# The second block's 24 conditioning tiles: from matmuls in the heads to VectorE beside the two feed-forwards

### Which function is being tuned?

```
# second block, c is (1, 1024), ada_w is (2, 1024, 6 * 1024)
cond = jax.nn.silu(c)
for l in range(DEPTH_2):
    mod = (cond @ ada_w[l] + ada_b[l])[:, None, :]
    sh_m, sc_m, g_m, sh_f, sc_f, g_f = jnp.split(mod, 6, axis=-1)
    ...
    h = x * (1.0 + sc_m) + sh_m
    if l % 2 == 0:
        y = even_mixer(h, ...)
    else:
        y = spatial_gating_mixer(h, ...)
    x = layer_norm(ALPHA * x + (1.0 + g_m) * y, ln_g[l, 0], ln_b[l, 0])
    h = x * (1.0 + sc_f) + sh_f
    if l % 2 == 0:
        y = swiglu(h, ffn_w_gate[e], ffn_w_up[e], ffn_w_down[e])
    else:
        y = moe_swiglu(h, ...)
    x = layer_norm(ALPHA * x + (1.0 + g_f) * y, ln_g[l, 1], ln_b[l, 1])
```

### Which lines change?

The second block's 24 tiles leave the stream plan and `condition()`; their weights stand at the end of the weight array. A new class `Side` brings 12 of them beside each feed-forward through two slots of its own. VectorE multiplies each of a tile's eight 512-column parts by that part's conditioning number of the partition and adds it to an accumulator, six such operations after each of the first 16 steps. TensorE adds over the partitions with 12 matmuls after step 18 (`add_rows`), ScalarE copies, TensorE turns the rows into columns with four narrow matmuls (`turn`), VectorE adds the bias. The feed-forward's up products rotate over three PSUM banks and not four. In the heads, eight tiles of the first block stay, one at the first step of each head. The conditioning vector of the second block is a column of its own (`cond2`), and one window is left.

```diff
@@ -135,7 +135,7 @@
 
 def stream_plan():
 
-    return (column_tiles(2 * D) + column_tiles(4 * D) + column_tiles(4 * D) + column_tiles(6 * D) * DEPTH_2 + column_tiles(D) + ffn_tiles(FFN)
+    return (column_tiles(2 * D) + column_tiles(4 * D) + column_tiles(4 * D) + column_tiles(D) + ffn_tiles(FFN)
             + column_tiles(D) + [3 * P * KT] + column_tiles(D) + ffn_tiles(FFN)
             + column_tiles(2 * D) + column_tiles(D))
 
@@ -339,12 +339,11 @@
                 nc.scalar.activation(buf[:, g], core.ps[:, g], ACT.Copy).then_inc(S["mod_rows_sb"].up(1), 1)
 
             act.wait_ge(early_landed, 16 * len(early))
-            act.wait_ge(*S["cleared"].at(3))
+            act.wait_ge(*S["cleared"].at(2))
             inputs = core.col("cond", KT, CONDS)
             nc.scalar.activation(cond[:, :, 0:CONDS], inputs, ACT.Silu).then_inc(S["silu_done"].up(1), 1)
-            for n, r in enumerate((0, CONDS - 1)):
-                at = (MOD_REST, STRIP)[n] - 1
-                nc.scalar.activation(windows[n][:, :, at:at + 1], inputs[:, :, r:r + 1], ACT.Silu).then_inc(S["silu_done"].up(1), 1)
+            nc.scalar.activation(window[:, :, MOD_REST - 1:MOD_REST], inputs[:, :, 0:1], ACT.Silu).then_inc(S["silu_done"].up(1), 1)
+            nc.scalar.activation(cond2, inputs[:, :, CONDS - 1], ACT.Silu).then_inc(S["silu_done"].up(1), 1)
             for g in range(NORM_TILES // 2):
                 copy(g)
             act.wait_ge(middle_landed, 16 * len(middle))
@@ -751,8 +750,8 @@
     READ, SOLVE, DS, QUERY = (slice(n * P, (n + 1) * P) for n in range(4))
     NL = len(LEVELS)
     LV = (1,) + LEVELS
-    TILES = MOD_REST + DEPTH_2 * MOD_TILES
-    assert TILES == STRIP
+    TILES = MOD_REST
+    assert TILES == HEADS
     order = ((0, 1, 2, 3), (1, 0, 3, 2))
     ZONE = 2 * CHUNKS * P
     HALF = P // 2
@@ -830,7 +829,7 @@
             def condition():
                 u = told[0]
                 told[0] += 1
-                window, at = (windows[0], MOD_REST - 1 - u) if u < MOD_REST else (windows[1], STRIP - 1 - u)
+                at = MOD_REST - 1 - u
                 tile = w.take(pe).rearrange("p (k c) -> p k c", k=KT)
                 for kk in range(KT):
                     j = kk % STREAMS
@@ -895,13 +894,11 @@
                         value_rows(h)
                     if i == 11:
                         attention_products(h)
-                    if i in (3, 8, 12):
+                    if i == 0:
                         condition()
 
             decays(0)
-            condition()
             products(0)
-            condition()
             pe.wait_ge(*S["rt_clear"].at(1))
             for h in range(HEADS):
                 pe.wait_ge(*S["masked"].at((NL + 1) * h + 1))
@@ -943,8 +940,6 @@
                     beside(h, 2 * n + 2)
             for i in range(11):
                 beside(HEADS, i)
-                if i in (0, 1, 3, 4, 6, 7):
-                    condition()
             assert told[0] == TILES
 
             pe.wait_ge(*S["mod_rows_sb"].at(1))
@@ -1197,17 +1192,87 @@
                 nc.vector.tensor_tensor(o, o, along(flat(f_sc.scale[:, 2 * m:2 * m + 2]), P), ALU.mult).then_inc(S["out_scaled"].up(1), 1)
             dve.wait_ge(*S["mod_columns"].at(1))
             sums = P_[:, 0:4 * STRIP].rearrange("p (j u) -> p u j", u=STRIP)
-            for dst, bias, first in ((mod, b_mod, 0), (mods[0], ada_b[:, 0:48], MOD_REST), (mods[1], ada_b[:, 48:96], MOD_REST + MOD_TILES)):
-                tiles = dst.shape[1] // 4
-                nc.vector.tensor_tensor(dst.rearrange("p (u j) o -> p u (j o)", j=4), sums[:, first:first + tiles],
-                                        bias.rearrange("p (u j) -> p u j", j=4), ALU.add).then_inc(S["mod_added"].up(1), 1)
+            nc.vector.tensor_tensor(mod.rearrange("p (u j) o -> p u (j o)", j=4), sums[:, 0:TILES],
+                                    b_mod.rearrange("p (u j) -> p u j", j=4), ALU.add).then_inc(S["mod_added"].up(1), 1)
             for m in range(HEADS // 2):
                 dve.wait_ge(*S["out_turned"].at(m + 1))
                 o = k[:, m]
                 nc.vector.tensor_tensor(o, ps[:, m], gate[:, 2 * m:2 * m + 2].rearrange("p h t -> p (h t)"), ALU.mult).then_inc(S["gated"].up(1), 1)
 
 
-def ffn(core, name, norm, rhs, plan, act_buf, finish, conv=None):
+class Side:
+
+
+    SLOTS = 2
+    STEPS = 6
+
+    def __init__(self, core, layer, cond, bias, mod):
+        self.core, self.cond, self.bias, self.mod = core, cond, bias, mod
+        self.first = len(core.w.plan) + EXPERTS * (GATE_UP_TILES + DOWN_TILES) + layer * MOD_TILES
+        self.slots, self.acc = core.take(self.SLOTS, KT, GROUP), core.take(MOD_TILES, GROUP)
+        self.rows, self.pick = core.take(GROUP), core.take(2 * STRIP)
+        self.loaded = [core.counted(s) for s in ("tri_g", "masked")]
+        self.S = {s: core.counted(shared) for s, shared in dict(
+            added="x_added", rows="mod_rows", rows_sb="mod_rows_sb", columns="mod_columns", done="mod_added",
+            chain="pool_chain", pick="rt_clear").items()}
+        self.ps = core.ps[:, 3]
+
+    def load(self, sp, u):
+        if u >= self.SLOTS:
+            sp.wait_ge(*self.S["added"].at(u - self.SLOTS + 1))
+        n = u % self.SLOTS
+        sp.dma_start(self.slots[:, n].rearrange("p k c -> p (k c)"), self.core.w.dram[self.first + u]).then_inc(self.loaded[n].up(16), 16)
+
+    def steps(self, dve, f):
+
+        for n in range(f * self.STEPS, min((f + 1) * self.STEPS, MOD_TILES * KT)):
+            u, k = divmod(n, KT)
+            acc, tile, c = self.acc[:, u], self.slots[:, u % self.SLOTS, k], self.cond[:, k:k + 1]
+            if k == 0:
+                dve.wait_ge(*self.loaded[u % self.SLOTS].at(16 * (u // self.SLOTS + 1)))
+                ins = self.core.nc.vector.tensor_scalar(acc, tile, c, None, ALU.mult)
+            else:
+                dve.wait_ge(*self.S["chain"].at((KT - 1) * u + k))
+                ins = self.core.nc.vector.scalar_tensor_tensor(acc, tile, c, acc, ALU.mult, ALU.add)
+            ins.then_inc(self.S["added" if k == KT - 1 else "chain"].up(1), 1)
+
+    def add_rows(self, pe):
+        pe.wait_ge(*self.S["added"].at(MOD_TILES))
+        pe.wait_ge(*self.S["pick"].at(2))
+        for u in range(MOD_TILES):
+            r, j = divmod(u, STREAMS)
+            mm = self.core.nc.tensor.matmul(self.ps[j * STRIP:(j + 1) * STRIP], self.pick[:, STRIP - 1 - r:2 * STRIP - 1 - r], self.acc[:, u],
+                                            start=(r == 0), stop=(r == MOD_TILES // STREAMS - 1))
+        mm.then_inc(self.S["rows"].up(1), 1)
+
+    def copy_rows(self, act):
+        act.wait_ge(*self.S["rows"].at(1))
+        self.core.nc.scalar.activation(self.rows, self.ps, ACT.Copy).then_inc(self.S["rows_sb"].up(1), 1)
+
+    def turn(self, pe):
+        pe.wait_ge(*self.S["rows_sb"].at(1))
+        ident = self.core.const("ident").rearrange("p (j r) -> p j r", j=STREAMS)[:, :, 0:MOD_TILES // STREAMS]
+        for b in range(GROUP // P):
+            mm = self.core.nc.tensor.matmul(self.ps[:, b * MOD_TILES:(b + 1) * MOD_TILES], self.rows[:, b * P:(b + 1) * P], ident, start=True, stop=True)
+        mm.then_inc(self.S["columns"].up(1), 1)
+
+    def clear(self, dve):
+        nc = self.core.nc
+        nc.vector.memset(self.pick, 0.0).then_inc(self.S["pick"].up(1), 1)
+        dve.wait_ge(*self.S["pick"].at(1))
+        nc.vector.memset(self.pick[:, STRIP - 1:STRIP], 1.0).then_inc(self.S["pick"].up(1), 1)
+
+    def write(self, dve):
+
+        dve.wait_ge(*self.S["columns"].at(1))
+        sums = self.ps[:, 0:GROUP // P * MOD_TILES].rearrange("p (b j r) -> p r j b", b=GROUP // P, j=STREAMS)
+        mod = self.mod.rearrange("p (r j b) o -> p r j (b o)", j=STREAMS, b=GROUP // P)
+        bias = self.bias.rearrange("p (r j b) -> p r j b", j=STREAMS, b=GROUP // P)
+        for r in range(MOD_TILES // STREAMS):
+            self.core.nc.vector.tensor_tensor(mod[:, r], sums[:, r], bias[:, r], ALU.add).then_inc(self.S["done"].up(1), 1)
+
+
+def ffn(core, name, norm, rhs, plan, act_buf, finish, side, conv=None):
 
 
 
@@ -1215,7 +1280,8 @@
     nc, w = core.nc, core.w
     S = {s: core.counted(s) for s in ("up_ready", "up_used", "gated", "act_ready", "act_used", "pad_zero", "padded", "conved", "chain")}
     tiles = sum(n for _, n in plan) // P
-    banks = 4
+    banks = 3
+    ROWS_AT, COPY_AT, TURN_AT = tiles - 4, tiles - 3, tiles - 2
 
     def acc(m):
         return core.ps[:, 4 + m // 2, (m % 2) * T:(m % 2 + 1) * T]
@@ -1223,7 +1289,11 @@
     with nc.Block(no_gpsimd_drain=True) as block:
         @block.sync
         def _(sp):
-            w.issue(sp, w.taken + 3 * len(plan) + RING)
+            start = w.taken
+            for u in range(MOD_TILES):
+                w.issue(sp, start + RING + 3 * u // 4)
+                side.load(sp, u)
+            w.issue(sp, start + 3 * len(plan) + RING)
 
         @block.tensor
         def _(pe):
@@ -1267,6 +1337,10 @@
```

(38 more changed lines are left out.)

### What does the profiler show before the change?

How to read it: one execution, slowest core, us unless ns; L and a number is a source line. 1 busy time by engine, 2 the same in 40 slices (tenths; PEclk the granted TensorE clock), 3 DMA queues, 4 the chain that set the end, 5 groups by cost and what they waited for, 6 DMA issues and landing times. The chain is left out here.

```text
span 2313.0 us, 28695 instructions
## 1 busy us (share of the span) xinstructions
PE 2082.2 (90%) x12434; PEld 1291.6 (56%) x12434; DVE 488.6 (21%) x1066; ACT 337.5 (15%) x741; POOL 217.3 (9%) x228
## 2 busy tenths in 40 slices
PE   5999799998999966899998878998999899989896
PEld 3745567666888844688887663333333333333433
DVE  1554355543111112210002230010100010001102
ACT  3312233321100012110002210000000000000001
POOL 0110766630000000000000000000000000000000
PEclk8999999998999976899999979999999999999998
DMA  9212555566224431223333009899899989998883
GB/s 399 76 73 99 193 197 197 192 249 260 109 110 164 154 145 73 73 78 141 147 133 139 1 28 428 359 424 428 350 403 424 428 350 402 424 428 376 346 373 154
DMA packets 40908, 550.85 MB, mean 238 GB/s; under 512 B 4560, under 2 KB 6736, under 8 KB 6992
## 3 DMA queue, kind: packets, MB, share of 16 engines
q1 hardware_dynamic: 40496, 545.97, 58.1%
q10 hardware_dynamic: 288, 3.05, 0.3%
HBM read 547.96 MB, written 1.05 MB: 237 GB/s over the span
## 5 line engine op out<-in xcount | busy, mean ns | idle before, releaser
L1240 PE MATMUL ps<-arena,ring 128*128 128x256 f32 x1408 | 316.0, 383 | 8.1 <-ACT arena L435 8.1
L1240 PEld LDWEIGHTS ps<-arena,ring 128*128 128x128 f32 x1408 | 269.8, 192 | 47.7 <-issue 8.8
L1990 PE MATMUL ps<-ring,arena 128*64 128x512 f32 (+1 forms) x608 | 245.5, 560 | 0.0
L1989 PE MATMUL ps<-ring,arena 128*64 128x512 f32 (+1 forms) x544 | 215.7, 553 | 23.1 <-DMA ring<-weights 22.4
L1989 PE MATMUL ps<-arena 128*64 128x512 f32 (+1 forms) x480 | 190.4, 553 | 10.4 <-DMA arena<-weights 7.4
L591 PE MATMUL ps<-arena,ring 128*128 128x256 f32 (+1 forms) x512 | 170.8, 490 | 0.0
L1990 PE MATMUL ps<-arena 128*64 128x512 f32 (+1 forms) x416 | 161.3, 543 | 0.0
L1253 PE MATMUL ps<-arena,ring 128*128 128x256 f32 x704 | 158.8, 378 | 0.0
L1989 PEld LDWEIGHTS ps<-ring,arena 128*64 128x64 f32 x544 | 74.4, 140 | 145.8 <-issue 135.6
L496 PE MATMUL ps<-arena,ring 128*128 128x256 f32 x640 | 144.9, 389 | 9.2 <-ACT arena L435 4.1
L2023 PE MATMUL ps<-ring,arena 128*64 128x512 f32 (+1 forms) x688 | 138.2, 600 | 7.0 <-DMA ring<-weights 4.1
(11 more groups left out here) (311 smaller groups left out, 2267.1 us busy)
## 6 DMA issues: line engine op xcount, KB each, us to landing
ring<-weights SPq DMA_DIRECT2D x178, 2048.0 KB, 12.3
arena<-weights SPq DMA_DIRECT2D x76, 2048.0 KB, 20.1
ring<-weights SPq DMA_DIRECT2D x6, 1024.0 KB, 5.2
arena<-tokens SPq DMA_DIRECT2D x1, 2048.0 KB, 19.4
arena<-consts ACTq DMA_DIRECT2D x1, 1572.0 KB, 13.0
ring<-weights SPq DMA_DIRECT2D x1, 1536.0 KB, 6.6
arena<-params ACTq DMA_DIRECT2D x1, 1410.0 KB, 9.6
arena<-tokens SPq DMA_DIRECT2D x1, 1024.0 KB, 31.4
```

Source lines behind the costliest of these rows:

```text
L1240: mm = nc.tensor.matmul(core.ps[:, f % banks, half * T:(half + 1) * T], tile[:, k, j * P:(j + 1) * P], rhs[:, k], start=(k == 0), stop=(k ...
L1989: first = mm(bank[0:64, 0:t.cols], tokens[:, k], wa[:, k], start=(k == 0), stop=(k == KT - 1))
L1990: last = mm(bank[64:128, 0:t.cols], tokens[:, k], wb[:, k], start=(k == 0), stop=(k == KT - 1))
```

### How fast was the old version?

| | |
|---|---|
| time, median of three runs | 2319.27 us |
| the profiled execution's own time | 2315.02 us |
| its span | 2313.0 us |
| TensorE busy | 2082.2 us (90%) |
| VectorE busy | 488.6 us (21%) |
| ScalarE busy | 337.5 us (15%) |
| GpSimd busy | 217.3 us (9%) |
| mean rate of HBM | 237 GB/s |
| mean granted TensorE clock | 0.945 |
| the conditioning matmuls (line 837), first and last start | 244.5 and 523.9 us |
| first feed-forward, its up matmuls (line 1240) | from 576.5 us |
| last feed-forward, its up matmuls end | about 1211 us |

### What was expected?

Heads were taken as a chain through TensorE, ScalarE, VectorE and GpSimd, feed-forwards as bound by TensorE. A gain of 29 us less 16 gave 13 us, rounded up to 15: 2304 us, range 2287 to 2320.

### Faster or slower?

Change in run time: +0.22%.

The changed kernel takes 2325.09 us (median of 20 runs, 2320.5 to 2329.36), the kernel before 2320.18 us beside it (20 runs). The ratio is 1.0022, with a 95% interval of 1.0015 to 1.0028: 0.2% slower, 4.9 us. The profiled execution took 2322.22 us, its span is 2320.2 us.

A forecast was written before the change was run, and what follows sets the result against it.

The forecast's parts named there:

- 29 us gained in the heads and behind them: Heads and tail: removing conditioning tiles from TensorE gives 22 us for eight heads and 7 us after the last head.
- 16 us lost in the feed-forwards: Both feed-forwards: 7 us of added TensorE matmuls and 9 us of waiting for a late side tile.
- the tile at the end of each head: End of a head: TensorE idles another 1.84 us for GpSimd after this tile, so removing it gives almost nothing.
- the tile that stays: Head's first step: the one remaining tile falls partly into a wait and costs about 0.9 us.
- 2.7 us a head: Each head: two other removed tiles give most of their 1.9 us, less about 0.9 for the one kept; 22 us for eight.
- The wait at the end of a head: End of a head: TensorE idles another 1.84 us for GpSimd after the conditioning tile.
- VectorE gets its third side tile late, TensorE waits: Feed-forwards: third side tile issued after the fourth step, fourth activation about 4.5 us late, TensorE waits; 9 us for both.
- TensorE's own side work: Feed-forwards: 12 wide matmuls in four strips and four narrow ones add about 3.5 us each, 7 us in all.
- VectorE's work fits beside the feed-forward: Feed-forward steps: six more VectorE operations of about 0.65 us, 4 us a step, fit within TensorE's some 10.7 us.
- The six tiles behind the last head: Steps after the last head: each tile delays the next matmul about 1.2 us, so removing six gives 7 us.
- The clock as the way to slower: Heads: without filling tiles TensorE's clock falls, could take back 20 us, ending at 2324 us; slower by over 0.2%: 0.13.

### Why was the prediction wrong?

The prediction was 2304 us (2287 to 2320), faster; the kernel takes 2325.09 us, 4.9 us slower than before. It forecast 29 us gained in the heads and behind them, and 16 us lost in the feed-forwards; the traces show 14.7 us gained up to the projection and 21.6 us lost in the feed-forwards.

- **The main cause: TensorE's clock fell in the heads and took back some 10 us of their gain.** The prediction held that the tile at the end of each head, hidden in a wait for GpSimd, could go for almost nothing, and that the tile that stays would cost 0.9 us at the first step: 2.7 us a head, 22 us for eight. This is the step that failed. The eight heads gave 5.9 us; from head 2 to head 7 a head got 0.7 us shorter, 31.61 against 32.29 us. The hidden tile filled the wait. Without it TensorE idled 2.8 us, the granted clock then fell from 1.00 to 0.50, and the tile that stood right behind the wait took 3.3 us (2.6 to 3.6 in most heads) and not 1.9 (1061 ns per matmul and not 592). With eight idle matmuls added in that wait in seven heads, and nothing taken away, the seven tiles behind it took 1.9 us again, a head took 29.94 us, 2.35 less than before, and the kernel took 2314.8 us, 10.3 less than the changed one; with the kept tile moved into the wait, 2305.2 us, 19.9 less (8.7 and 18.3 us when each kernel is taken against the kernel before that was measured beside it). So with the clock held the forecast of 2.7 us a head nearly comes out, and the 0.9 us for the kept tile too: at full clock it cost 0.7 to 1.0 us more at the first step than in the wait.
- **The wait at the end of a head: misread, without harm.** The prediction took 1.84 us of idle time after the hidden tile for TensorE's. That is the idle time of the weight loads; the matmuls waited 0.94 us. The tile was hidden all the same, and without it the matmuls waited 2.76 us.
- **"VectorE gets its third side tile late, TensorE waits": right, mis-sized.** 9 us were forecast for both feed-forwards, 4.5 in each. TensorE waited 6.35 + 4.35 us. In the first feed-forward VectorE also has the convolution to do after the tile has landed: from there to the end of the fourth activation it takes 3.55 us, and 1.61 us in the second. The matmuls after each wait ran slow for another 2.4 + 1.8 us, 14.9 us in all. The second half of each stall, the fallen clock (0.50 behind the first wait), was not in the sum. With the third and fourth side tile loaded early, and nothing else changed, the kernel took 2311.2 us, 13.9 less.
- **TensorE's own side work: right.** 3.5 us in each feed-forward were forecast; with the third and fourth side tile loaded early the feed-forwards are 3.7 and 3.9 us longer than before.
- **VectorE's work fits beside the feed-forward: right.** Of the side operations seven in eight take 0.75 us each, the eighth 0.48 (0.65 forecast), and with the loads early TensorE waits for none of them. The Trainium skill's page VectorE: DVE Perf Modes, in its section on the TRN2 errata, gives 691 ns as measured for a float32 `tensor_tensor` addition of 512 elements; that is nearer to the 0.75 us that this trace shows for two tensors and a scalar than the 0.65 us that the prediction drew from a row of 624 ns.
- **The six tiles behind the last head: under-sized.** 7 us were forecast, 1.2 for each; from the first matmul behind the last head's last step to the projection it is 31.6 us before and 21.6 us after, 9.9 us less. The steps there show it: those that lost a tile take 0.9 to 1.0 us and not 2.5, some 1.5 us for each of the first five tiles.
- **The clock as the way to slower: the right mechanism, put at 13%.** It was priced by a whole stretch at clock 0.78 and spread over the heads. It needed no such stretch: one wait per head was enough, since the 16 matmuls of 512 columns of the kept tile stood right behind it. That its price of 20 us ended at 2324 us, next to the 2325.09 measured, is in part luck: holding the clock in seven heads gives back 10.3 us, and another 4.2 us of slow matmuls lay in the feed-forwards, where it was not looked for.

The heads' 29 us were there to be had: with the kept tile in the wait the projection starts 31.7 us earlier than before. With the tile in the wait and the early loads together the kernel takes 2287.7 us, 1.2% faster than before, though the forecast had the kept tile at the first step.

In most heads of the changed kernel the clock is 0.50 after a wait of about 2.8 us; after one of 0.9 us it mostly stays at 1.00. The Trainium skill's page TensorE: Matmul & The Clock Gate, in its section on HAM oscillation, describes a loop whose every turn begins slow because a wait comes before it; the trace agrees for seven of the eight kept tiles, with GpSimd in place of the DMA. That page's remedy is to arrange the loop so that TensorE stays warm, or to enlarge its work; the run with idle matmuls in the wait bears it out with 10.3 us.

### What carries over to other kernels?

Work that hides in a wait is not worthless: before it is taken out, ask what the engine's clock does without it, and do not leave wide matmuls right behind the wait that remains. When work moves beside another stage, follow the issue order of its loads in the queue, not only the time that the engine needs: a load behind another buffer's wait landed 17.7 us after its consumer had run dry, and the stall was paid twice, as the wait and as the slow matmuls after it. Adding a little dead work into a wait is a cheap experiment that separates the clock from the order of the work.

### What was not expected of the hardware?

The fall of the clock is not the same at every head. In one execution of the changed kernel the eight kept tiles took 3.64, 1.92, 2.63, 3.64, 3.31, 2.59, 3.64 and 3.27 us; the wait ahead of the first was 4.5 us, of the second 2.1 us, of the six behind it 2.76 us each. The length of the wait alone does not decide it: in the trace with the early loads, whose heads are the same, the second tile took 3.64 us behind a wait of 2.11 us. And the clock can fall with the wait filled: one head of the kernel before (from 409 us) and one of the kernel with the tile moved (from 339 us) had a granted clock of 0.50 (at 413 to 415 and at 342 to 344 us) though TensorE had waited only 0.93 us for GpSimd, and took 1.6 us longer than their neighbours.

A feed-forward matmul group after a stall of 6.35 us took 6.02 us, not twice its 3.62 us, so the clock rose again within the group (0.50 from 612 to 616 us, 1.00 from 618 us). Whether the 3.7 us that the first head loses when it starts with a tile come from the clock alone (0.69 granted between 244 and 280 us, 0.95 in the kernel before and 0.86 with the tile moved) was not tried by a run of its own: the added work stood only at the end of heads 1 to 7, and the clock there was 0.67.
